# Sample rows' q, k, v as fp32 products in four 32-column strips with a fold, in place of a fifth row tile

### What is the reference?

```python
def _layer(x, ...):
    hn = _rmsnorm(x, norm_w)
    u = hn @ w_in                      # x: 512 prompt rows, and 8 sample rows
    z_ssd, xbc, dt_raw, q, k, v, z_att, g_ssd, g_att = jnp.split(u, _split_points(), axis=-1)
    ...
    q = _rope(_rmsnorm(q.reshape(b, t, ATT_HEADS, ATT_HEAD_DIM), q_norm_w), pos)
    k = _rope(_rmsnorm(k.reshape(b, t, ATT_HEADS, ATT_HEAD_DIM), k_norm_w), pos)
    v = v.reshape(b, t, ATT_HEADS, ATT_HEAD_DIM)
    for g, (win, dil) in enumerate(ATT_GROUPS):     # three groups of 8 heads of 64
        ...
```

### What does the change do?

The fifth row tile goes. The sample rows are normalised once more into a small fp32 tile xS (128 x 8 x 32 columns, 8 of each 32 used). At the start of each half, four plain fp32 matmuls multiply xS with the unsplit weights, each into its own 32 partitions of bank 4. After half 1's four, ScalarE copies bank 4 to SBUF, and after two of that half's row tiles one fp32 matmul with a 0/1 matrix (fold) adds the four strips into the first 8 partitions of bank 4, where the code after it finds them as before. The load of an item waits also for the fp32 products of the item two before it.

```diff
+            use = proj("rm", g, s, 1)
+            out += [("strips", g, s), use]
...
             def proj_rows(i, g, s, half):
-                for t in range(NT + 1):
+                bk = banks[NT]
+                if half == 0:
+                    bk.take(pe, ("rm", g, s, NT))
+                if i == 0:
+                    pe.wait_ge(S["x_samples_ready"], 1)
+                for k in range(4):
+                    kk = 4 * half + k
+                    o = 32 * (kk % STRIPS)
+                    mm = pe.matmul(bk.tile[o:o + 32, :], xS[:, kk, :], raw[:, i % 2, 512 * k:512 * (k + 1)],
+                                   start=(kk < STRIPS), stop=(kk >= KD - STRIPS), skip_group_check=True)
+                mm.then_inc(bk.filled if half else S["raw_rows_used"], 1)
+                raw_ends[i] = (bk.filled, bk.uses["rm", g, s, NT]) if half else (S["raw_rows_used"], i // 2 + 1)
+                for t in range(NT):
+                    if half == 1 and t == 2:
+                        pe.wait_ge(S["strips_kept"], 3 * g + "qkv".index(s) + 1)
+                        bk = banks[NT]
+                        bk.take(pe, ("rs", g, s))
+                        pe.matmul(bk.tile[0:B, :], fold[:, :], strips[:, :], start=True, stop=True).then_inc(bk.filled, 1)
                     if s == "q" and t in BESIDE_HEADS.get(g, {}):
                         continue
...
-                    elif t == NT:
+                    elif t == NT - 1:
                         mm.then_inc(S["half_item_used"], 1)
...
             def load(i):
                 it = ITEMS[i]
                 if i >= 2:
                     sp.wait_ge(S["weight_low_ready"], i - 1)
+                    if ITEMS[i - 2][0] == "rm":
+                        sp.wait_ge(*raw_ends[i - 2])
...
+                elif op == "strips":
+                    g, s = a
+                    banks[NT].full(act, ("rm", g, s, NT))
+                    cp(strips[:, :], banks[NT].tile[0:32 * STRIPS, :]).then_inc(S["strips_kept"], 1)
+                    act.wait_ge(S["strips_kept"], 3 * g + "qkv".index(s) + 1)
+                    free(banks[NT])
...
                 elif op == "init":
                     dve.wait_ge(S["tables_loaded"], 32)
                     dve.wait_ge(S["row_scale_ready"], 1)
+                    ch.link(V.memset(xS[:, :, :], 0.0))
+                    ch.link(STT(out=xS[:, :, 0:B], in0=xw[:, :, 0:B], scalar=1.0,
+                                in1=par[:, PW_NORM:PW_NORM + KD].unsqueeze(2).to_broadcast([P, KD, B]), op0=ALU.mult, op1=ALU.mult))
+                    ch.link(TT(xS[:, :, 0:B], xS[:, :, 0:B], rs[:, 0:B].unsqueeze(1).to_broadcast([P, KD, B]), ALU.mult))
+                    ins = TT(fold[:, :], con[0:32 * STRIPS, C_ID:C_ID + B], con[0:32 * STRIPS, C_ID + 32:C_ID + 32 + B], ALU.add)
+                    for q in range(2, STRIPS):
+                        ch.link(ins)
+                        ins = TT(fold[:, :], fold[:, :], con[0:32 * STRIPS, C_ID + 32 * q:C_ID + 32 * q + B], ALU.add)
+                    ins.then_inc(S["x_samples_ready"], 1)
```

More of the change, by code:

```diff
@@ L83 @@
 SPREAD_FIRST = 5
+STRIPS = 4
 SLOTS_S = 4
@@ L120, in plan @@
                 out.append(("turn", g, 0))
-            whole("rm", g, s, 1)
+            use = proj("rm", g, s, 1)
+            out += [("strips", g, s), use]
         out.append(("turn", g, 1))
@@ L379, in hybrid_kernel @@
         nm = a1.tile("nm", [P, 2, NT])
+        strips = nc.alloc_sbuf_tensor_at("strips", [32 * STRIPS, T], F32, offset=oT_at)
+        xS = nc.alloc_sbuf_tensor_at("xS", [P, KD, 32], F32, offset=oT_at + 4 * T)
+        fold = nc.alloc_sbuf_tensor_at("fold", [32 * STRIPS, B], F32, offset=oT_at + 4 * T + 4 * 32 * KD)
         ai = Arena(nc, a0.at, end)
@@ L498, in hybrid_kernel @@
             neg_max_ready norm_scale_ready o_high_ready o_low_ready out_ready phase_ended prev_probs_turned
-            probs_ready probs_turned qk_columns_ready qk_normed qk_rows_ready qk_squared
+            probs_ready probs_turned qk_columns_ready qk_normed qk_rows_ready qk_squared raw_rows_used
             residual_loaded rope_sine_ready row_scale_ready rows_squared sample_decayed
@@ L504, in hybrid_kernel @@
             selectors_loaded self_scores_ready state_stored0 state_stored1
-            states_before_ready tables_loaded v_rows_ready v_stored weight_high_ready
+            states_before_ready strips_kept tables_loaded v_rows_ready v_stored weight_high_ready
             weight_low_ready weights_loaded0 weights_loaded1 x_high_ready x_low_ready xdt_ready
-            x_samples_kept y_gated y_high_ready y_low_ready y_normed y_squared y_stored0 y_stored1 z_samples_kept z_silu_ready
+            x_samples_kept x_samples_ready y_gated y_high_ready y_low_ready y_normed y_squared y_stored0 y_stored1 z_samples_kept z_silu_ready
             z_tanh_ready za_applied za_tanh_ready""".split()
@@ L512, in hybrid_kernel @@
         S = {n: sem("s_" + n) for n in names}
-        ends = {}
+        ends, raw_ends = {}, {}
         def cm_units():
@@ L599, in proj_rows @@
                         mm.then_inc(bk.filled, 1)
-                    elif t == NT:
+                    elif t == NT - 1:
                         mm.then_inc(S["half_item_used"], 1)
-                ends[i] = (banks[NT].filled, banks[NT].uses["rm", g, s, NT]) if half else (S["half_item_used"], i // 2 + 1)
+                ends[i] = (banks[NT - 1].filled, banks[NT - 1].uses["rm", g, s, NT - 1]) if half else (S["half_item_used"], i // 2 + 1)
             def proj_cols(i, units, tile, kind, j):
@@ L1194, in _ @@
                             for t in range(NT + 1):
-                                banks[t].full(act, ("rm", g, s, t))
+                                banks[t].full(act, ("rs", g, s) if t == NT else ("rm", g, s, t))
                                 dst = qS[:, 2, g, :] if t == NT else vv[:, t, :]
@@ L1206, in square @@
                             bk = row_bank(g, s, t)
-                            bk.full(act, ("rm", g, s, t))
+                            bk.full(act, ("rs", g, s) if t == NT else ("rm", g, s, t))
                             if n >= 2:
```

### Where does the old version spend its time?

The page is one execution under the profiler, slowest core; times in us unless marked ns, Lnnn a source line. Parts: engine busy times, 40 slices in busy tenths (PEclk is TensorE's granted clock), DMA queues, the critical chain, the costliest instruction groups (busy, mean ns, idle before and its releaser), DMA issues.

```text
span 1214.8 us, 19649 instructions
## 1 busy us (share of the span) xinstructions
PE 1113.7 (92%) x7838; PEld 1026.6 (85%) x7838; DVE 659.9 (54%) x936; ACT 496.8 (41%) x1130; POOL 214.5 (18%) x209
## 2 busy tenths in 40 slices
PE   4998999999998999877999999999998879489998
PEld 3887889978897889667998998998998879489998
DVE  6673517622752273356676676777653566734342
ACT  5224533344324543003546456446543456612120
POOL 0330003400340000000220121212110669400000
PEclk9998899989998999557999999999999889789999
DMA  8548005560241066252345443551576768431221
GB/s 341 206 165 320 2 1 207 192 242 1 107 178 63 2 204 233 84 203 94 109 159 210 179 159 141 213 210 55 213 292 260 275 245 316 187 140 70 105 90 51
DMA packets 29819, 198.14 MB, mean 163 GB/s; under 512 B 4104, under 2 KB 6280, under 8 KB 20224
## 3 DMA queue, kind: packets, MB, share of 16 engines
q1 hardware_dynamic: 25712, 183.35, 40.0%
q0 software_dynamic: 4016, 13.54, 2.8%
HBM read 180.16 MB, written 104.70 MB: 234 GB/s over the span
## 4 chain that ended last, share of the span: by engine, by line
PE 70%; DVE 11%; ACT 10%; issue 5%; POOL 3%; DMA 1%; SPq 0%; DVEq 0%; ACTq 0%; POOLq 0%
PE bank L624 33%; PE bank L596 16%; ACT wH L1142 2%; PE bank L890 2%; ACT slot L1435 2%; DVE cacc L1580 2%; PE bank L721 2%; PE bank L819 2%; PE bank L684 2%; PE bank L773 2%; POOL t L1086 2%; PE bank L660 1%; PE bank L908 1%; PE bank L882 1%; PE bank L900 1%
## 5 line engine op out<-in xcount | busy, mean ns | idle before, releaser
L1516 DVE TENSOR_TENSOR wL<-w_raw,wH 128x2048 fp32r<-128x2048 f32 (+1 forms) x63 | 152.0, 2413 | 171.7 <-ACT wH L1142 169.5
L624 PE MATMUL bank<-xH,wH 128*128 128x260 f32 x976 | 209.7, 297 | 11.4 <-DVEq L1460 6.3
L624 PE MATMUL bank<-xL,wH 128*128 128x260 f32 x976 | 199.3, 286 | 0.0
L624 PE MATMUL bank<-xH,wL 128*128 128x260 f32 x976 | 199.3, 286 | 0.0
L1142 ACT CAST wH<-w_raw 128x2048 fp32r<-128x2048 f32 (+1 forms) x63 | 119.0, 1888 | 135.3 <-PE bank L624 86.3
L624 PEld LDWEIGHTS bank<-xH,wH 128*128 128x128 f32 x976 | 153.5, 193 | 22.1 <-issue 19.9
L624 PEld LDWEIGHTS bank<-xL,wH 128*128 128x128 f32 x976 | 153.8, 193 | 0.0
L624 PEld LDWEIGHTS bank<-xH,wL 128*128 128x128 f32 x976 | 153.5, 192 | 0.0
L596 PE MATMUL bank<-wH,xH 128*128 128x512 f32 x336 | 136.8, 407 | 9.8 <-DVE xL L1495 5.8
L596 PE MATMUL bank<-wL,xH 128*128 128x512 f32 x336 | 134.7, 401 | 0.0
L596 PE MATMUL bank<-wH,xL 128*128 128x512 f32 x336 | 134.5, 400 | 0.0
(11 more groups left out here) (285 smaller groups left out, 1946.5 us busy)
## 6 DMA issues: line engine op xcount, KB each, us to landing
w_raw<-in_weights SPq DMA_DIRECT2D x62, 1024.0 KB, 5.4
out_kvs<-in_cache SPq DMA_DIRECT2D x16, 2044.0 KB, 10.3
ring<-in_cache SPq DMA_DIRECT2D x48, 256.0 KB, 3.1
slot<-in_state_ssm SPq DMA_DIRECT2D x16, 512.0 KB, 3.9
out_ssm_s<-slot POOLq DMA_DIRECT2D x16, 512.0 KB, 4.3
out_kvs<-in_cache SPq DMA_DIRECT2D x8, 508.0 KB, 9.6
out_kvp<-st POOLq DMA_DIRECT2D x9, 256.0 KB, 2.3
out_kvp<-vv POOLq DMA_DIRECT2D x9, 256.0 KB, 4.5
```

The costliest lines, as they stand in the source:

```text
L624: mm = pe.matmul(bk[hf].tile[:, 0:HALF], wslot(w, i)[:, k, s * P:(s + 1) * P], x[:, k, hf * HALF:(hf + 1) * HALF], start=(k == 0 and n == ...
L1516: TT(wL[:, i % 2, 0:k * n], raw[:, i % 2, 0:k * n], wH[:, i % 2, 0:k * n].bitcast(F32), ALU.subtract)\
```

### How long did it take before?

| what | value |
|---|---|
| time, median of 3 (lowest to highest) | 1218.6 us (1213.98 to 1219.43) |
| the profiled execution's own time | 1216.68 us |
| its span in the trace | 1214.8 us |
| PE (TensorE) busy | 1113.7 us, 92% |
| DVE (VectorE) busy | 659.9 us, 54% |
| ACT (ScalarE) busy | 496.8 us, 41% |
| POOL (GpSimd) busy | 214.5 us, 18% |
| line 596, three kinds of matmul, 336 of each | 136.8 + 134.7 + 134.5 us |
| mean granted TensorE clock, share of full speed | 0.935 |

### What was predicted before the run?

TensorE was taken to bound the q, k, v projections, with bank 4's late release deciding: 47 us late starts plus 12 us slow matmuls plus 1.5 us set-up less 9 us saved, +52 us with parallel strips; 1272 us, range 1245 to 1320.

### What happened to the run time?

Slower: a run takes 4.7% more time than it did.

The changed kernel took 1277.7 us (median of four; 1272.67 in its profiled execution) against 1219.0 us before: ratio 1.0471, 95% interval 1.044 to 1.0503. It is slower.

The account below looks back on a forecast made before the run.

Parts of the forecast that it names:

- The bank comes free 22.8 us plus the strips after a second half's start, and TensorE waits for it: At q to k and k to v: the next projection's first matmuls wait for bank 4 until VectorE has normalised the sample rows.
- The second halves of k and v start 8 us late, and some 2 us more for the slow clock: At q to k and k to v, six times: start at 35.7 instead of 27.9 us, 47 us; slower matmuls after idling, 12 us.
- The strips cost 0.88 us side by side or 3.5 us in turn: Four fp32 matmuls per half in bank 4: estimated 0.88 us if parallel, 3.5 us if in turn; no row shows which.
- the +97 that was given: Whole kernel: the forecast's summed loss in us if the four strips run in turn.
- The halves without a wait save 9 us: Projection halves not held by bank 4: the change saves 9 us there.
- Set-up costs 1.5 us: Set-up on VectorE: adds 1.5 us.
- The forecast's +52 us: Whole kernel: the forecast's summed loss if the four strips run in parallel.
- The way to the other side, 1210 us with the bank free early: Bank 4 free early enough to hide; low weight split still holds those six, 9 us remain, 1210 us; faster given 5%.
- 50 for the tiles, less 16 for the strips and 8 for the folds: TensorE work: fifth tile removed, 18 times 2.8 us, 50 us; four strips added per half, 0.88 us if parallel; folds 8 us.

### Why was the prediction right?

The main cause of the outcome is the early use of bank 4. The strip products open each projection and need the bank whose previous content, the sample rows of the projection before, VectorE scales last of five tiles. TensorE waited for it six times, 64.9 us in all. With k's sample rows in a bank of their own those waits were gone and the kernel took 1218.2 us, as before the change; and the old kernel, given only the new order (fifth tile first, no strips), took 1289.5 us with 59.3 us of the same waits. So the loss is shown both ways.

- *The bank comes free 22.8 us plus the strips after a second half's start, and TensorE waits for it.* Right: it was freed at 56.73 us, 23.9 us after the start at 32.87 us. The chain of VectorE and GpSimd ran on at its 3.3 to 4 us per tile, whatever TensorE did.
- *The second halves of k and v start 8 us late, and some 2 us more for the slow clock.* Right: from 32.87 to 71.10 us are 38.2 us, against 27.9 before. The first half of k, at the low clock for its first 3.7 us, took 14.17 us instead of the 12.32 us that it took with no wait ahead: 1.85 us. The six spans of this kind, from the start of a second half of q or k to the start of the next second half, grew by 9.6 to 10.4 us each, 59.9 us together; the forecast had 59 (47 and 12).
- *The strips cost 0.88 us side by side or 3.5 us in turn.* They run side by side. (For strips in turn the same terms add up to some 99 us and not to the +97 that was given, which decides nothing here.) The Trainium skill (TensorEngine Tiling (Array Packing), Tiling Modes) says that different tiles work in parallel, and the trace agrees with 1.06 us for four strips. The estimate for them was a quarter too small all the same: a first half took 12.32 us with strips and four tiles against 13.98 with five, so a set of strips costs 1.14 us beside four tiles of 2.8 us.
- *The halves without a wait save 9 us.* This is the term that was mis-sized. Where nothing waits, a first half saves 1.66 us (13.98 less 12.32), a second half, with the fold, 0.50 us (13.98 less 13.48): three of each, 6.5 us. In the changed kernel's trace it came to 2.8 us, as one of the six, the second half of group 0's v with the attention behind it, took 2.8 us longer than before.
- *Set-up costs 1.5 us.* The first row matmul came 1.0 us later, but the second half of group 0's q began 1.9 us earlier (32.87 us, before 34.76), one tile being gone: no loss is left of this term.

With each trace cut at the starts of the halves, these are the sums in us, from the trace's start to the start of the projections' last row matmul (the six spans are those just named, a half being one of the two weight items of a projection):

| kernel | the six spans | all else | together |
|---|---|---|---|
| before | 173.2 | 205.1 | 378.3 |
| changed | 233.1 | 200.7 | 433.8 |
| changed, k's sample rows in a bank of their own | 174.4 | 197.6 | 372.0 |
| before, fifth tile first | 238.7 | 208.9 | 447.6 |
| before, shorter normalisation | 165.7 | 203.1 | 368.8 |
| changed, own bank and shorter normalisation | 156.6 | 201.5 | 358.1 |

The change added 59.9 us to the six spans and took 4.4 us from all else, 55.5 us in sum. The forecast's +52 us lies below that mainly because it took 7.5 us from all else (9 less 1.5).

*The way to the other side, 1210 us with the bank free early.* With the bank free the kernel took 1218.2 us. The mechanism was named rightly: the low weight split, behind the normalisation, then holds TensorE (13.5 us of waits, six times), and the six spans take 174.4 us, as before the change (173.2). The gain in all else was there too, some 7.5 us, and the stage ended 6.3 us earlier. It didn't reach the time of the whole kernel; where it was lost behind this stage stays open.

The 26 us of TensorE time that the change seemed to save by the forecast's own numbers (50 for the tiles, less 16 for the strips and 8 for the folds) were 19.4 us at best, nine times 1.66 and nine times 0.50. With the normalisation shortened in both kernels, strips in a free bank were worth 11.6 us, and the stage ended 10.7 us earlier (368.8 and 358.1). There the first halves and the start saved 13.3 us, and six of the nine second halves 0.2 to 0.5 us each. The other three took 4.8 us more: two second halves of v with the attention behind them (2.6 and 0.9 us), and group 2's q (1.2 us), with 1.7 us of wait ahead of its fold. Why the attention took longer stays open.

### What carries over to other kernels?

An instruction that moves to the front of its engine's queue takes its waits along: look up when the buffer that it writes is given back, and by which step of which engine, before counting the work that it saves. A buffer used last in every round hides a late release; used first, it exposes all of it. And where two chains run nearly level (here, from one second half to the next, 27.9 us on TensorE and 27.7 us until VectorE's low split is done), look at both: with the bank free, less work on TensorE left the six spans as they were (174.4 us, before 173.2), and with VectorE's chain shortened in both kernels it took 9.1 us off them (165.7 to 156.6). That VectorE could scale the sample rows ahead of the prompt tiles was not tried.

### What did the runs show of the hardware?

Four fp32 matmuls of 128 x 32 by 512 columns into different 32-partition strips of one bank took 1.06 us together, hardly more than the 0.88 us estimated for one. In the stream of 128-wide matmuls, 0.23 us apart, a set of strips and a fold cost some 1.1 to 1.3 us each, 0.2 to 0.4 us more than the estimate for the products themselves. The Trainium skill (TensorEngine Tiling (Array Packing), Key Properties) says that a change of tiling mode drains TensorE; the extra time fits that, but no run here separates it.

After a wait of 10.5 us the granted clock stood at 0.50 of full speed for 3.6 us. In the kernel before, the matmuls after a wait of 1.83 us first ran 0.24 us apart, and then, from 333.86 us on, 0.43 us apart for 3 us. A short wait didn't always do this: with k's sample rows in a bank of their own, four strips right after a wait of 3.04 us took 1.06 us, as at the high clock.
